# Three weight slots instead of two multiplied as h arrives, and four banks for the first block's projections

## The chip, the cores and the metric

The kernel runs on one core of a Trainium2 chip. Its time is device time in microseconds (us) from the start to the end of the program. The engines are named as the profile does: PE (TensorE, matmuls; PEld is its weight load), DVE (VectorE), ACT (ScalarE), POOL (GpSimd) and SP (SyncE, which here only issues transfers; SPq is its queue of issues).

## The reference

The input x has 512 positions of 1024 features. Two layers of a first block are followed by two layers of a second block, all in float32.

```python
def first_block(x, ...):                       # two layers of this
    h = rmsnorm(x, g[0]); x = x + 0.5 * rmsnorm(swiglu(h, gate0, up0, down0), g[1])
    h = rmsnorm(x, g[2]); x = x + rmsnorm(token_mixer(h, w_in, w_out, ...), g[3])
    h = rmsnorm(x, g[4]); x = x + 0.5 * rmsnorm(swiglu(h, gate1, up1, down1), g[5])

def second_block(x, ...):                      # two layers of this
    proj = x @ w_in
    mix = concatenate([hgrn2_mixer(...), nsa_mixer(...)]) @ w_out
    x = layer_norm(ALPHA * x + mix, ln1_g, ln1_b)
    ffn = (silu(x @ w_gate) * (x @ w_up)) @ w_down
    x = layer_norm(ALPHA * x + ffn, ln2_g, ln2_b)
```

swiglu(h) is (silu(h @ gate) * (h @ up)) @ down, with an inner width of 2816. token_mixer projects h to 24 slots of columns, runs dilated, differential and stick-breaking attention over them, and multiplies by w_out. hgrn2_mixer and nsa_mixer are a gated recurrence and a sparse attention. The mixers themselves are not touched by the change.

## The kernel before

Activations lie transposed: a tile of 128 features by 512 positions is a chunk, and h has eight of them. Each product is made in three matmuls of reduced precision, because weights and activations are split into a coarse part and the rest (hH and hL for h, wH and wL for weights): hH with wH, hL with wH, hH with wL (`product`, L241 to L247).

**Weight slots.** The weights come in slots of 128x1024, and every slot of a projection is eight chunks, so 24 matmuls of 128x512 into one bank of PSUM. SP loads the slots in a fixed order into a ring of two buffers (`load`, L250). ACT copies a slot to its coarse part (`hi`, L274, instruction L281), which waits for the transfer and for PE to be done with slot n-2, whose buffers of wH and wL it takes over (`slots_done`). POOL makes the rest (`lo`, L283, instruction L289). PE waits for the rest with `landed`. Besides the two buffers there is one spare, spareH and spareL, which lies over the end of the FFN's activations guL and is free outside the down projection. It holds slot n+2 of the stages listed in `spares`. Its `hi` doesn't wait for PE.

**Joints.** At the end of a stage the result is normalised and the next h is made chunk by chunk. ACT makes the root of the mean square (`act_root`, L349 and L351). DVE then works through `dve_post` (L392): `scaled` (L381) multiplies by the gain and the root, `moved` (L388) adds to x, and `rest` (L374) makes hL, once ACT has made hH (`act_split`, L353; instruction L364, and L366 for the squares). The second block's layer norm has the same chain with `act_ln` and with other instructions for `scaled` and `moved`. PE starts the next stage's first two slots n and n+1 in `pair_of` (L406): for each chunk it waits for h, and multiplies that chunk with both slots. Slot n+2, the spare, follows whole, and then slot n+3, n+4 and so on. Where the new h is itself to be normalised, the squares are added up by one long DVE reduction (`sum_x_squares`, L323), and PE turns the sum into the statistics (`pe_stat_in`, L341, and L339 where columns are wanted) behind slot n+2.

There are such joints, in each layer of the first block, from the first FFN to the projections, from the mixer's output to the second FFN, and from the second FFN to the next layer; in each layer of the second block from the mixer's output to the FFN and from the FFN to the next layer. That makes ten. The end of each layer starts the next one: its first two slots are multiplied within the layer that ends, and the next layer begins with slot n+2. The last layer does the same, and its products are not used. For the very first layer a prologue does this, in which PE also makes a bias table with eight matmuls (L1085, the flips).

**Between layers** there is a barrier for all engines; semaphores are then cleared and set to the counts in `found`, which say what has been done in advance. SP issues the transfers of the new layer's small parameters first (L1136 in the first block, L1873 in the second), then the weights.

**Order.** Each engine runs its own list of instructions, written out by hand, in the order of its function; nothing is reordered. The functions are `pe_ffn`, `pe_proj_T` (the projections whose result is transposed; its banks are used in turn, and DVE or ACT empties them, counted in `tp_free`), `act_silu`, `act_down` and `act_ffn`, `pool_silu`, `pool_down`, `pool_ffn`, and the blocks of the layers. `los` and `act_hi` are loops of `lo` and `hi` over slots. `act_y` squares a tile of the down projection's result for the norm.

Of the kernel before, what the change touches and what calls it, by code (L numbers as in the profile page):

```python
# [71 lines left out]
def build(nc, t):  # L72
    ctx = ExitStack()
    with ctx:
# [331 lines left out]
        def pair_of(eng, n, h0, banks=(0, 2)):  # L406

            landed(eng, n + 1)
            for kc in range(KD):
                eng.wait_ge(h_ready, h0 + kc + 1)  # L410
                for u, out in enumerate(bank[b][:, :] for b in banks):
                    mm = product(eng, out, n + u, kc * P, (kc + 1) * P, hH[:, kc, :], hL[:, kc, :],
                                 kc == 0, kc == KD - 1)
                    if kc == KD - 1:
                        mm.then_inc(slots_done, 1)

        def pe_ffn(eng, c, n0, h0, free, stat=None):


            def slot(i, k, u, per=0):  # L420
                n = n0 + 2 * k + u
                landed(eng, n, i, 4)
                for kc in range(KD):
                    mm = product(eng, bank[k + 2 * u][:, :], n, kc * P, (kc + 1) * P,
                                 hH[:, kc, :], hL[:, kc, :], kc == 0, kc == KD - 1, per)
                mm.then_inc(slots_done, 1)

            if n0:
                eng.wait_ge(g_free, KF * c + 1)
                pair_of(eng, n0, h0)  # L430
            eng.wait_ge(g_free, KF * c + 2)
            slot(0, 1, 0)
            if stat is not None:
                pe_stat_in(eng, stat)
            slot(0, 1, 1)
            with eng.Fori(1, KF // 2) as i:
                for k in range(2):
                    eng.wait_ge(g_free, i * 2 + (KF * c + k + 1))
                    for u in range(2):
                        slot(i, k, u, 4)  # L440
            n1 = n0 + 2 * KF

            def down(m, i=0, per=0, first=False):
                free(eng, m, i, per)
                kc = 0
                for s, tiles_ in enumerate(DOWN):
                    n = n1 + 3 * m + s
                    landed(eng, n, i, 3 * per)
                    for b in range(tiles_):
                        if first and kc in (0, KF - 2, KF - 1):  # L450

                            eng.wait_ge(g_free, KF * (c + 1) + 2 - (2, 1, 0)[(0, KF - 2, KF - 1).index(kc)])
                        mm = product(eng, bank[4 + m % 2][:, :], n, b * P, (b + 1) * P,
                                     guH[:, kc, :], guL[:, kc, :], kc == 0, kc == KF - 1)
                        kc += 1
                    mm.then_inc(slots_done, 1)

            down(0, first=True)
            down(1)
            with eng.Fori(0, 3) as i:  # L460
                down(2, i, 2)
                down(3, i, 2)
# [33 lines left out]
        def act_silu(eng, c, n0, stat=None):  # L496
# [11 lines left out]

            if n0:
                hi(eng, n0 + 2)  # L510
            hi(eng, n0 + 3)
# [13 lines left out]
        def pool_silu(eng, n0):  # L525
            for k in range(0 if n0 else 1, 4):
                lo(eng, n0 + 2 + k)
# [4 lines left out]
        def act_down(eng, n1, take):  # L532
# [8 lines left out]
            for m in (KD - 2, KD - 1):  # L541
                for s in range(3):
                    hi(eng, n1 + 3 * m + s + 2, WIDE)
                take(m, 0, 0)

        def pool_down(eng, n1):
# [6 lines left out]
        def act_ffn(eng, c, r, n0, q):  # L553


            act_silu(eng, c, n0, q)
            act_down(eng, n0 + 2 * KF, lambda m, i, per: act_y(eng, r, n0 + 2 * KF, 3, m, i, per))
            act_root(eng, q + 1, EPS_RMS)

        def pool_ffn(eng, n0):  # L560
            pool_silu(eng, n0)
            pool_down(eng, n0 + 2 * KF)

        def dve_ffn(eng, c, n0, scaled):
# [30 lines left out]
        T_BANKS = (0, 2)  # L595
        V_BANKS = ((3, 4, 5, 6), (7, 4, 5, 6))

        def pe_proj_T(eng, n0, a, z, banks, h0=None, stat=None):
# [3 lines left out]
            if h0 is not None:  # L602
                pair_of(eng, n0, h0, banks[0:2])
                j = a + 2
            for j in range(j, z):
# [7 lines left out]
                mm.then_inc(slots_done, 1)  # L613
                if stat is not None and j == 2:
                    pe_stat_in(eng, stat, columns=True)

        def dve_proj_T(eng, n0, scales):

            for j, f in enumerate(scales):
                eng.wait_ge(slots_done, n0 + j + 1)  # L620
                eng.scalar_tensor_tensor(projT[:, j, :], bank[j % 3][:, :], f, rs,
                                         ALU.mult, ALU.mult).then_inc(tp_free, 1)

        def act_proj_T(eng, n0, a, z, place, scale, forget):


            for j in range(a, z):
                n = n0 + j - a
                eng.wait_ge(slots_done, n + 1)
                p = place(j)  # L630
                eng.activation(projT[:, p, :], bank[T_BANKS[j % 2]][:, :], ACT.Copy, scale=scale(p)).then_inc(tp_free, 1)
                if n:
# [364 lines left out]
        def pe_out(eng, n0, free, made):  # L997
# [11 lines left out]
            for m in range(KD):  # L1009
# [4 lines left out]

        found = {"slot_in0": 32, "slot_in1": 32, "w_hi": 3, "w_lo": 3, "slots_done": 2, "h_hi": KD, "h_ready": KD,
                 "xsq_ready": KD, "g_free": 2, "sq_used": 2, "y_done": 2}
# [32 lines left out]
        with nc.Block() as block:  # L1049
# [27 lines left out]
            def _(pe):  # L1077
                pe.wait_ge(tab_in, 64)
                for n, c in enumerate((0, 320)):
                    pe.matmul(bank[4 + n][0:8, 0:320], rb, onehot[:, c:c + 320], start=True, stop=True).then_inc(c_out, 1)  # L1080
                pair_of(pe, 0, 0)
                pe.wait_ge(w_in1, 32)

# [48 lines left out]
        with nc.Fori(0, DEPTH) as layer:  # L1132
            with nc.Block() as block:
# [18 lines left out]
                def _(pe):  # L1152
                    pe_ffn(pe, 0, n_ffn0, 0, rms_free(0), stat=0)
                    pe_stat_out(pe, 0)
                    pe_proj_T(pe, n_in, 0, 16, (0, 1, 2), h0=8, stat=1)
                    pe.wait_ge(r_steps, 1)
# [8 lines left out]
                    pe_stat_out(pe, 2)  # L1165
                    pair_of(pe, n_next, 24)

                @block.scalar
                def _(act):
                    act_ffn(act, 0, 0, n_ffn0, 0)  # L1170
                    act.wait_ge(par_in, 64)
                    act_split(act, 0, gcol[:, 16:24], True)
                    act_hi(act, n_in + 2, 2)
                    act_root(act, 2, EPS_RMS)
# [9 lines left out]
                    for m in range(KD):  # L1184
                        act_y(act, 1, n_out, 1, m)
                        hi(act, n_out + m + 2)
                    act_root(act, 3, EPS_RMS)
                    act_split(act, 8, gcol[:, 32:40], True)
                    act_ffn(act, 1, 2, n_ffn1, 4)
                    act_split(act, 16, gnext, True)  # L1190
                    hi(act, n_next + 2)

# [43 lines left out]
                def _(pool):  # L1236
                    pool_ffn(pool, n_ffn0)
                    los(pool, n_in + 2, n_out + 2)
                    pool_diff(pool)
                    los(pool, n_out + 2, n_ffn1 + 2)  # L1240
                    pool_ffn(pool, n_ffn1)
                    lo(pool, n_next + 2)

# [625 lines left out]
        with nc.Fori(0, DEPTH) as layer:  # L1869
            with nc.Block() as block:  # L1870
# [24 lines left out]
                def _(pe):  # L1895
                    pe_proj_T(pe, n_in2 + 2, 2, 4, T_BANKS)
                    pe_proj_N(pe, n_in2 + 4, (1, 3, 4, 5))
# [17 lines left out]
                    pe_layer_norm(pe, 1)  # L1915
                    pair_of(pe, n_next2, 16)

                @block.scalar
                def _(act):
# [19 lines left out]
                    for m in range(KD):  # L1939
                        hi(act, n_out2 + m + 2)  # L1940
                    act_ln(act, 0)
                    act_split(act, 0, None, False)
                    act_silu(act, 0, n_ffn2)
                    act_down(act, n_ffn2 + A, lambda m, i, per: None)
                    act_ln(act, 1)
                    act_split(act, 8, None, False)
                    hi(act, n_next2 + 2)

# [29 lines left out]
                def _(pool):  # L1978
                    los(pool, 3, n_out2 + 2)
                    pool_hgrn(pool)  # L1980
                    los(pool, n_out2 + 2, n_ffn2 + 2)
                    pool_ffn(pool, n_ffn2)
                    lo(pool, n_next2 + 2)

# [184 lines left out]
```

## Time and profile before

| | |
|---|---|
| time, median of 3 runs | 3957.86 us (3957.15 to 3958.45) |
| the profiled execution's own time | 3952.53 us |
| span of that execution | 3950.7 us |
| granted TensorE clock over the span | 0.95 |
| busy share of the span | PE 92%, PEld 72%, DVE 40%, POOL 36%, ACT 31% |

The span runs from the first to the last instruction. In the rows further down a timeline row gives the start of an instruction (us from the span's start), its duration, engine, line, operation, output and input; in square brackets how long the engine had stood idle before it and what released it. Instructions of a kind that follow each other directly are put in one row, with their count in the trace behind the x. The granted clock is a share of full speed: 1.00 is 2.4 GHz and 0.50 is 1.2 GHz.

### The profile page before, as it was taken

To read this page: it belongs to the slowest core of one execution; us is meant where nothing else is said; L and a number is where in the kernel's file an instruction comes from. 1 tells how busy PE (TensorE), PEld (TensorE's weight loads), DVE (VectorE), ACT (ScalarE), POOL (GpSimd) and SP (SyncE) were. 2 spreads that over 40 slices of the span, in tenths; PEclk is the share of its full clock that TensorE was granted. 3 is DMA by queue.
4 is the path that set the end of the run, shared out by engine and by line. 5 is a ranking of instruction groups with operands and counts; after the bars stand their busy time and mean duration, and the time that the engine had idled before them with its cause. 6 is when DMAs were issued, how large, how long until landed. Compare 5 with 4: busy or idle time off the path is not lost. (4 is left out here: it accounts for less than half of the span.)

```text
span 3950.7 us, 45486 instructions
## 1 busy us (share of the span) xinstructions
PE 3642.5 (92%) x16148; PEld 2842.8 (72%) x16148; DVE 1598.1 (40%) x2540; ACT 1244.3 (31%) x2098; POOL 1432.5 (36%) x615
## 2 busy tenths in 40 slices
PE   8999988999989999988999898789999897789998
PEld 5888764688868887746888676556888675458886
DVE  4441335444244423254543325734330329533322
ACT  2222245322232222353222333443222342632222
POOL 3444320244434443302444334203444244014443
PEclk9999997999999999979999999889999999799999
DMA  4223310222222233201222321002223220012332
GB/s 146 96 93 99 107 59 0 64 96 96 96 77 96 95 98 105 80 1 43 96 96 95 114 80 39 33 17 76 98 94 98 97 82 1 33 43 91 98 97 87
DMA packets 85524, 307.14 MB, mean 78 GB/s; under 512 B 11109, under 2 KB 11749, under 8 KB 83854
## 3 DMA queue, kind: packets, MB, share of 16 engines
q1 hardware_dynamic: 85390, 305.38, 23.4%
q8 instruction: 80, 1.31, 0.1%
q14 instruction: 54, 0.44, 0.0%
HBM read 301.13 MB, written 4.21 MB: 77 GB/s over the span
## 5 line engine op out<-in xcount | busy, mean ns | idle before, releaser
L289 POOL TENSOR_TENSOR wL<-ring,wH 128x1024 fp32r<-128x1024 f32 x536 | 1307.0, 2438 | 2009.7 <-ACT wH L281 2009.7
L245 PE MATMUL bank<-hH,wH 128*128 128x512 f32 x2816 | 1115.8, 396 | 88.6 <-DVE hL L374 46.5
L246 PE MATMUL bank<-hL,wH 128*128 128x512 f32 x2816 | 1108.5, 394 | 0.0
L247 PE MATMUL bank<-hH,wL 128*128 128x512 f32 x2816 | 1107.3, 393 | 0.0
L281 ACT ACTIVATE wH<-ring 128x1024 fp32r<-128x1024 f32 x536 | 563.3, 1051 | 1364.3 <-PE bank L247 1167.5
L245 PEld LDWEIGHTS bank<-hH,wH 128*128 128x128 f32 x2816 | 536.7, 191 | 220.3 <-issue 66.6
L247 PEld LDWEIGHTS bank<-hH,wL 128*128 128x128 f32 x2816 | 536.4, 190 | 113.5
L246 PEld LDWEIGHTS bank<-hL,wH 128*128 128x128 f32 x2816 | 537.2, 191 | 112.1 <-issue 1.0
L245 PE MATMUL bank<-guH,wH 128*128 128x512 f32 x1056 | 410.8, 389 | 0.0
L246 PE MATMUL bank<-guL,wH 128*128 128x512 f32 x1056 | 410.8, 389 | 0.0
L247 PE MATMUL bank<-guH,wL 128*128 128x512 f32 x1056 | 410.8, 389 | 0.0
L246 PEld LDWEIGHTS bank<-guL,wH 128*128 128x128 f32 x1056 | 198.2, 188 | 41.2
L245 PEld LDWEIGHTS bank<-guH,wH 128*128 128x128 f32 x1056 | 198.2, 188 | 41.2
L247 PEld LDWEIGHTS bank<-guH,wL 128*128 128x128 f32 x1056 | 198.2, 188 | 40.9
L585 DVE CAST guH<-gfull 128x512 f32 x132 | 213.1, 1614 | 19.6 <-DVE gfull L583 4.1
L578 DVE TENSOR_TENSOR gfull<-bank,work 128x512 f32<-128x512 f32 x88 | 60.8, 690 | 379.9 <-PE bank L247 379.9
L318 DVE TENSOR_TENSOR acc<-acc,work 128x512 f32<-128x512 f32 x36 | 66.4, 1845 | 338.1 <-ACT work L480 338.1
L587 DVE TENSOR_TENSOR guL<-gfull,guH 128x512 f32 x132 | 190.5, 1443 | 16.2
L507 ACT ACTIVATE work<-work 128x512 f32<-128x512 f32 x88 | 55.6, 632 | 424.1 <-DVE work L575 423.9
L583 DVE TENSOR_TENSOR gfull<-work,bank 128x512 f32<-128x512 f32 x44 | 30.3, 688 | 297.7 <-PE bank L247 284.6
L1825 DVE SCALAR_TENSOR_TENSOR yT<-xT,bank 128x512 f32<-128x512 f32 (+1 forms) x32 | 22.0, 688 | 276.3 <-PE bank L247 276.3
L655 PE MATMUL bank<-wH,hH 128*128 128x512 f32 (+1 forms) x320 | 119.2, 373 | 5.7 <-POOL wL L289 3.7
(231 smaller groups left out, 3795.9 us busy)
## 6 DMA issues: line engine op xcount, KB each, us to landing
ring<-in_w SPq DMA_DIRECT2D x376, 512.0 KB, 3.3
ring<-in_down SPq DMA_DIRECT2D x96, 448.0 KB, 3.1
ring<-in_down SPq DMA_DIRECT2D x48, 512.0 KB, 3.3
ring<-in_next SPq DMA_DIRECT2D x16, 512.0 KB, 3.3
mix<-in_table SPq DMA_DIRECT2D x2, 2560.0 KB
mix<-bias SPq DMA_DIRECT2D x2, 2048.0 KB
ring<-in_vg SPq DMA_DIRECT2D x8, 280.0 KB, 2.8
xT<-in_xT SPq DMA_DIRECT2D x4, 512.0 KB, 7.0
```

What stands on the lines that cost most here:

```text
L245: eng.matmul(out, a, hi, start=first, stop=False)
L246: eng.matmul(out, a, lo, start=False, stop=False)
L247: return eng.matmul(out, b, hi, start=False, stop=last)
L281: eng.activation(parts_of(n, per)[0][:, 0:width], ring[:, n % NSLOT, 0:width], ACT.Copy).then_inc(w_hi, 1)
L289: eng.tensor_tensor(l[:, 0:width], ring[:, n % NSLOT, 0:width], h[:, 0:width], ALU.subtract).then_inc(w_lo, 1)
L318: eng.tensor_tensor(acc, acc, sq[:, m % 2, :], ALU.add).then_inc(sq_used, 1)
L507: eng.activation(tmp[:, k, :], src, ACT.Silu).then_inc(silu_ready, 1)
L578: eng.tensor_tensor(full, up, rs, ALU.mult).then_inc(gsteps, 1)
L583: eng.tensor_tensor(full, tmp[:, k, :], up, ALU.mult).then_inc(gsteps, 1)
L585: eng.tensor_copy(at_h, full).then_inc(gsteps, 1)
L587: eng.tensor_tensor(at_l, full, at_h, ALU.subtract).then_inc(g_free, 1)
L655: eng.matmul(out, x, a, start=(kc == 0), stop=False)
```

## The change

At every joint three slots are now multiplied chunk by chunk, in a new `three_of`, which waits for the spare's rest (`landed(n + 2)`) before its first matmul. To have the spare ready by then, its `hi` stands right behind the root and ahead of `act_split`. The last `hi` of the down projection, which loads slot n+1 of the next stage, stands behind the last `act_y` instead of ahead of it. The statistics of the squares (`pe_stat_in`) come right behind the three slots.

The layers no longer begin with slot n+2, since it has been multiplied in the layer before (`found` has three slots done), and so the prologue multiplies slot 2, as a whole slot, behind its pair and ahead of the flips. The first block's transposed projections go through four banks in turn (0 to 3) instead of three, and its value projections through banks 4 to 7 both times. In the second block the projections begin with slot 3, and the third one is emptied from bank 1.

```diff
+        def three_of(eng, n, h0, banks=(0, 2, 1)):
+
+            landed(eng, n + 2)
+            for kc in range(KD):
+                eng.wait_ge(h_ready, h0 + kc + 1)
+                for u, out in enumerate(bank[b][:, :] for b in banks):
+                    mm = product(eng, out, n + u, kc * P, (kc + 1) * P, hH[:, kc, :], hL[:, kc, :],
+                                 kc == 0, kc == KD - 1)
+                    if kc == KD - 1:
+                        mm.then_inc(slots_done, 1)
...
         def pe_ffn(eng, c, n0, h0, free, stat=None):
...
             if n0:
-                eng.wait_ge(g_free, KF * c + 1)
-                pair_of(eng, n0, h0)
+                eng.wait_ge(g_free, KF * c + 2)
+                three_of(eng, n0, h0)
             eng.wait_ge(g_free, KF * c + 2)
-            slot(0, 1, 0)
             if stat is not None:
                 pe_stat_in(eng, stat)
             slot(0, 1, 1)
...
-            if n0:
-                hi(eng, n0 + 2)
             hi(eng, n0 + 3)
...
         def pool_silu(eng, n0):
-            for k in range(0 if n0 else 1, 4):
+            for k in range(1, 4):
                 lo(eng, n0 + 2 + k)
...
             for m in (KD - 2, KD - 1):
-                for s in range(3):
+                for s in range(3 if m < KD - 1 else 2):
                     hi(eng, n1 + 3 * m + s + 2, WIDE)
                 take(m, 0, 0)
+            hi(eng, n1 + B + 1, WIDE)
...
             act_root(eng, q + 1, EPS_RMS)
+            hi(eng, n0 + FFN_SLOTS + 2)
...
             pool_down(eng, n0 + 2 * KF)
+            lo(eng, n0 + FFN_SLOTS + 2)
...
-        V_BANKS = ((3, 4, 5, 6), (7, 4, 5, 6))
+        V_BANKS = ((4, 5, 6, 7), (4, 5, 6, 7))
...
             if h0 is not None:
-                pair_of(eng, n0, h0, banks[0:2])
-                j = a + 2
+                three_of(eng, n0, h0, banks[0:3])
+                j = a + 3
+                if stat is not None:
+                    pe_stat_in(eng, stat, columns=True)
...
-                if stat is not None and j == 2:
-                    pe_stat_in(eng, stat, columns=True)
...
-                eng.scalar_tensor_tensor(projT[:, j, :], bank[j % 3][:, :], f, rs,
+                eng.scalar_tensor_tensor(projT[:, j, :], bank[j % 4][:, :], f, rs,
...
-        found = {"slot_in0": 32, "slot_in1": 32, "w_hi": 3, "w_lo": 3, "slots_done": 2, "h_hi": KD, "h_ready": KD,
+        found = {"slot_in0": 32, "slot_in1": 32, "w_hi": 3, "w_lo": 3, "slots_done": 3, "h_hi": KD, "h_ready": KD,
...
                 pair_of(pe, 0, 0)
+                landed(pe, 2)
+                for kc in range(KD):
+                    mm = product(pe, bank[1][:, :], 2, kc * P, (kc + 1) * P, hH[:, kc, :], hL[:, kc, :],
+                                 kc == 0, kc == KD - 1)
+                mm.then_inc(slots_done, 1)
                 pe.wait_ge(w_in1, 32)
...
-                    pe_proj_T(pe, n_in, 0, 16, (0, 1, 2), h0=8, stat=1)
+                    pe_proj_T(pe, n_in, 0, 16, (0, 1, 2, 3), h0=8, stat=1)
...
-                    pair_of(pe, n_next, 24)
+                    three_of(pe, n_next, 24)
...
                     act_split(act, 0, gcol[:, 16:24], True)
-                    act_hi(act, n_in + 2, 2)
+                    act_hi(act, n_in + 3, 1)
...
                     act_root(act, 3, EPS_RMS)
+                    hi(act, n_ffn1 + 2)
                     act_split(act, 8, gcol[:, 32:40], True)
                     act_ffn(act, 1, 2, n_ffn1, 4)
                     act_split(act, 16, gnext, True)
-                    hi(act, n_next + 2)
...
-                    pe_proj_T(pe, n_in2 + 2, 2, 4, T_BANKS)
+                    pe_proj_T(pe, n_in2 + 3, 3, 4, T_BANKS)
+                    pe.wait_ge(tp_free, 3)
...
-                    pair_of(pe, n_next2, 16)
+                    three_of(pe, n_next2, 16)
...
                     act_ln(act, 0)
+                    hi(act, n_ffn2 + 2)
                     act_split(act, 0, None, False)
                     act_silu(act, 0, n_ffn2)
                     act_down(act, n_ffn2 + A, lambda m, i, per: None)
                     act_ln(act, 1)
+                    hi(act, n_next2 + 2)
                     act_split(act, 8, None, False)
-                    hi(act, n_next2 + 2)
```

How this stands on the engines is shown at three places. The first is ACT at the end of the first FFN in the first block. L281 is `hi` (x3: three slots in a row), L480 or L490 the last act_y, L349 and L351 the root, L364 and L366 the eight steps of act_split, of which the first stands here. Before:

```order
L281 ACTIVATE wH<-ring 128x1024 x3
L480 ACTIVATE work<-bank 128x512
L349 ACTIVATE work<-bank 128x512
L351 ACTIVATE work<-work 128x512
L364 ACTIVATE hH<-xT,small 128x512
L366 ACTIVATE yT<-xT 128x512
...
L281 ACTIVATE spareH<-ring 128x1024
L281 ACTIVATE wH<-ring 128x1024
```

After:

```order
L281 ACTIVATE wH<-ring 128x1024 x2
L490 ACTIVATE work<-bank 128x512
L281 ACTIVATE wH<-ring 128x1024
L349 ACTIVATE work<-bank 128x512
L351 ACTIVATE work<-work 128x512
L281 ACTIVATE spareH<-ring 128x1024
L364 ACTIVATE hH<-xT,small 128x512
L366 ACTIVATE yT<-xT 128x512
```

The spare's `hi` has moved from behind the eight steps to ahead of them, and one `hi` from ahead of the last act_y to behind it. The `lo` that follows each of them on POOL keeps its place in POOL's own row.

The second place is PE at the same joint, from the last chunk of h to the first matmul of slot n+3; L339 and L341 are the statistics. Before:

```order
L247 MATMUL bank1<-hH_51,wL_55 128x512
L245 MATMUL bank2<-hH_51,spareH_62 128x512
...
L247 MATMUL bank2<-hH_51,spareL_63 128x512
L339 MATMUL bank7<-mats_58,acc_68 128x1 x4
L341 MATMUL bank6<-acc_68,mats_58 128x512
L245 MATMUL bank0<-hH_51,wH_54 128x512
```

After:

```order
L245 MATMUL bank1<-hH_51,wH_54 128x512
L246 MATMUL bank1<-hL_52,wH_54 128x512
L247 MATMUL bank1<-hH_51,wL_55 128x512
L245 MATMUL bank2<-hH_51,spareH_62 128x512
L246 MATMUL bank2<-hL_52,spareH_62 128x512
L247 MATMUL bank2<-hH_51,spareL_63 128x512
L339 MATMUL bank7<-mats_58,acc_68 128x1 x4
L341 MATMUL bank6<-acc_68,mats_58 128x512
L245 MATMUL bank3<-hH_51,wH_54 128x512
```

Between the last matmul on slot n+1 and the statistics 24 matmuls on the spare stood before; three stand there now. Slot n+3 goes to bank 3 instead of bank 0.

The third place is PE from the prologue into the first layer; L1085 or L1101 are the flips, the branches are the ends of the blocks. Before:

```order
L247 MATMUL bank2<-hH_51,wL_55 128x512
L1085 MATMUL bank6<-mix_69 128x512
L1085 MATMUL bank7<-mix_69 128x512
...
L1132 UNCONDITIONAL_BRANCH
L1151 UNCONDITIONAL_BRANCH
L245 MATMUL bank1<-hH_51,spareH_62 128x512
L246 MATMUL bank1<-hL_52,spareH_62 128x512
```

After:

```order
L247 MATMUL bank1<-hH_51,spareL_63 128x512
L1101 MATMUL bank6<-mix_69 128x512
L1101 MATMUL bank7<-mix_69 128x512
...
L1148 UNCONDITIONAL_BRANCH
L1167 UNCONDITIONAL_BRANCH
L341 MATMUL bank6<-acc_68,mats_58 128x512
L245 MATMUL bank3<-hH_51,wH_54 128x512
```

Slot 2 has moved from behind the layer's start to ahead of the flips, and the layer starts with the statistics.

## Rows read from the trace of the kernel before

**Rows 1.** The page: busy time by engine, and a group (busy us, mean ns, idle).

```profile
PE 3642.5 (92%) x16148; PEld 2842.8 (72%) x16148; DVE 1598.1 (40%) x2540; ACT 1244.3 (31%) x2098; POOL 1432.5 (36%) x615
...
L289 POOL TENSOR_TENSOR wL<-ring,wH 128x1024 fp32r<-128x1024 f32 x536 | 1307.0, 2438 | 2009.7 <-ACT wH L281 2009.7
```

**Rows 2.** Timeline of the first layer's joint from the first FFN to the projections.

```profile
400.62 0.75 DVE L381 SCALAR_TENSOR_TENSOR work<-yT,small,work 128x512 f32<-128x512 f32 x1 [0.51 <-ACT work L351]
...
402.02 0.74 DVE L381 SCALAR_TENSOR_TENSOR work<-yT,small,work 128x512 f32<-128x512 f32 x1
...
404.96 0.77 PE L245 MATMUL bank<-hH,wH 128*128 128x512 f32 x1 [5.66 <-DVE hL L374]
...
416.51 7.54 DVE L323 TENSOR_REDUCE acc<-yT 128x512 f32<-128x4096 f32 x1
...
417.36 2.39 POOL L289 TENSOR_TENSOR spareL<-ring,spareH 128x1024 fp32r<-128x1024 f32 x1 [17.31 <-ACT spareH L281]
...
419.80 0.50 PE L245 MATMUL bank<-hH,spareH 128*128 128x512 f32 x1 [0.92 <-POOL spareL L289]
...
425.37 0.95 PE L339 MATMUL bank<-mats,acc 128*128 128x1 f32 x8
...
429.36 0.50 PE L245 MATMUL bank<-hH,wH 128*128 128x512 f32 x1 [2.08 <-DVE mix L621]
```

**Rows 3.** Windows, PE alone: us, PE busy (matmuls), granted clock, DMA share, GB/s.

```profile
406.36:409.78 3.42, 3.42 (x9) 0.50 0.68 293
410.98:414.16 3.18, 3.18 (x15) 1.00 0.00 0
430.85:434.20 3.35, 3.35 (x9) 0.50 0.20 38
2703.50:2727.20 23.70, 23.70 (x96) 0.91 0.14 46
```

**Rows 4.** Timeline, DVE beside POOL; last a line's group (lowest/median/highest ns, first to last).

```profile
745.51 2.34 POOL L289 TENSOR_TENSOR wL<-ring,wH 128x1024 fp32r<-128x1024 f32 x1 [3.04 <-ACT wH L281]
...
747.00 1.41 DVE L381 SCALAR_TENSOR_TENSOR work<-yT,small,work 128x512 f32<-128x512 f32 x1 [0.50 <-ACT work L351]
...
L1369 DVE TENSOR_TENSOR mix<-mix x32: 554/577/2671, 2265.3 to 3120.1; 64x248 f32<-64x248 f32 x32
```

**Rows 5.** Timeline of the first layer's joint from the mixer to the second FFN.

```profile
763.55 7.56 DVE L323 TENSOR_REDUCE acc<-yT 128x512 f32<-128x4096 f32 x1
...
772.49 1.02 PE L341 MATMUL bank<-acc,mats 128*128 128x512 f32 x2
...
780.96 0.49 PE L245 MATMUL bank<-hH,wH 128*128 128x512 f32 x1 [1.96 <-DVE guL L587]
```

**Rows 6.** Timeline of the prologue and of the first layer's start.

```profile
29.19 1.02 PE L1085 MATMUL bank<-mix 128*128 128x512 f32 x2
...
41.02 7.47 DVE L323 TENSOR_REDUCE acc<-yT 128x512 f32<-128x4096 f32 x1 [2.95 <-PEq L1117]
...
41.18 0.47 PE L245 MATMUL bank<-hH,spareH 128*128 128x512 f32 x1 [4.38 <-PEq L1117]
...
48.55 1.12 PE L341 MATMUL bank<-acc,mats 128*128 128x512 f32 x2
...
57.27 0.49 PE L245 MATMUL bank<-hH,wH 128*128 128x512 f32 x1 [2.11 <-DVE guL L587]
```

**Rows 7.** Timeline at layer switches: the first, the second and the third.

```profile
1141.03 2.38 POOL L289 TENSOR_TENSOR spareL<-ring,spareH 128x1024 fp32r<-128x1024 f32 x1 [17.30 <-ACT spareH L281]
...
1146.87 0.34 SPq L1136 DMA_DIRECT2D small<-in_gains  x1
...
2269.02 1.06 ACT L281 ACTIVATE wH<-ring 128x1024 fp32r<-128x1024 f32 x1 [4.63 <-DMA ring<-in_w]
...
3095.48 0.39 PE L247 MATMUL bank<-hH,wL 128*128 128x512 f32 x1
...
3099.32 0.34 SPq L1873 DMA_DIRECT2D mix<-in_par  x1
```

More of the change, by code:

```diff
@@ L630, in act_proj_T @@
                 p = place(j)
-                eng.activation(projT[:, p, :], bank[T_BANKS[j % 2]][:, :], ACT.Copy, scale=scale(p)).then_inc(tp_free, 1)
+                eng.activation(projT[:, p, :], bank[1 if j == 2 else T_BANKS[j % 2]][:, :], ACT.Copy, scale=scale(p)).then_inc(tp_free, 1)
                 if n:
@@ L1237, in _ @@
                     pool_ffn(pool, n_ffn0)
-                    los(pool, n_in + 2, n_out + 2)
+                    los(pool, n_in + 3, n_out + 2)
                     pool_diff(pool)
-                    los(pool, n_out + 2, n_ffn1 + 2)
+                    los(pool, n_out + 2, n_ffn1 + 3)
                     pool_ffn(pool, n_ffn1)
-                    lo(pool, n_next + 2)
             with nc.Block() as block:
@@ L1980, in _ @@
                     pool_hgrn(pool)
-                    los(pool, n_out2 + 2, n_ffn2 + 2)
+                    los(pool, n_out2 + 2, n_ffn2 + 3)
                     pool_ffn(pool, n_ffn2)
-                    lo(pool, n_next2 + 2)
             with nc.Block() as block:
```

## The prediction

> **What bounds the kernel now.** I read the page first: TensorE (PE) is busy for 92% of the span, no other engine for more than 40%, and the costliest work of another engine is POOL's `lo`, 536 times 2.44 us, which waits for ACT's `hi` [rows 1]. So inside the stages PE sets the time, and a change can win only where PE stands still or runs at its low clock. Such places are the joints, where a norm ends and its h arrives chunk by chunk. I therefore read the timeline of one of them, the end of the first FFN [rows 2], and the windows for the clock in and behind it [rows 3]. At the full clock fifteen matmuls take 3.18 us (granted clock 1.00, that is 2.4 GHz; some 0.2275 us from start to start by the longer stretches), at the low one nine take 3.42 us (0.50, that is 1.2 GHz). A slot is 24 matmuls, 5.46 us at full clock.
>
> In that joint PE starts at 404.96, when the first hL lands, and runs some eleven matmuls at the low clock because it stood still for 5.66 us before. The pair's 48 matmuls need 48 x 0.2275 + 11 x 0.2 = 13.1 us, and they end at about 418.9, 13.9 us after the start. So PE hardly waits for h within the pair. It arrives every 1.9 us; a pair's chunk costs 1.37 us at full clock and 2.56 at the low one, and what was lost at the start is caught up only at the end. The idle that three slots could fill is therefore less than a microsecond, and the third slot's 5.46 us lengthens the chunk by chunk part nearly in full. What the change does win here is the wait for POOL, 0.92 us, since the spare's `lo` came late, at 417.36 [rows 2].
>
> **The change part by part.** The forecast is the sum of three effects: the h chain is disturbed, the next weight slot is late, and a slot of PE work moves across the layer switches.
>
> *POOL's `lo` in the h chain.* Before, the spare's `hi` stood behind act_split, and its `lo` (417.36 to 419.75) ran beside DVE's long reduction, which kept its 7.54 us [rows 2]. Now `hi` stands right behind the root. The root ends 0.51 us ahead of the first `scaled` (L381, 400.62) [rows 2]; with 1.05 us for `hi` and a hand-over `lo` runs from about 401.6 to 404.0, just as DVE makes the first chunks. How DVE fares beside a `lo` shows elsewhere: an L381 issued at 747.00 inside a `lo` that ran 745.51 to 747.85 took 1.41 us, not 0.74, and ended 0.56 us after it [rows 2, 4]. So the L381 of 402.02 would end near 404.6, not at 402.76, and everything behind it on DVE slips by about 1.9 us. I take 1.95 at the joints of the RMS norm and 2.15 at those of the layer norm, whose chain differs in one operation. The bounds are 0, if the two never meet, and 2.39 + 0.56 = 2.95. DVE's chain has operations back to back, so it could keep POOL out as well; but in the 32 back-to-back L1369 one took 2671 ns where the median is 577, which is POOL getting in between two of them [rows 4]. The Trainium skill says the same of who loses (SBUF — State Buffer, "Who interferes with whom": a two-input DVE instruction and a reading GpSimd instruction exclude each other, and issue order decides). By that rule a chain that always issues first would hold POOL off altogether, which is the third rival below; the L1369 row speaks against it.
>
> *The next slot at a joint.* Slot n+3 reuses the buffer of n+1. Before, n+1 was done after the pair, and its `hi` and `lo` were hidden by the spare's 5.46 us. Now n+1 ends three matmuls (0.68 us) ahead of the end of all three slots, so n+3 starts 1.05 (`hi`) + 2.39 (`lo`) + some 0.4 of hand-overs - 0.68 = 3.15 us after that end. Three slots last 72 x 0.2275 + 11 x 0.2 = 18.6 us.
> - First FFN to projections, twice: end at 404.96 + 1.95 + 18.6 = 425.5, the reduction at 426.0, so the statistics columns come at 426.1, not 425.37; n+3 at 429.0 (behind the statistics), where before it was at 429.36 because the three banks were full (2.08 us on DVE's L621) [rows 2]. The fourth bank takes that wait away. -0.4 each, -0.8.
> - Mixer out to second FFN, twice: the statistics wait for the reduction, whose end at 771.11 slips by 1.95; they came at 772.49 behind the spare slot and now come at 773.25. PE's next wait, for DVE's L587 at 780.96, hangs on them and slips alike [rows 5]. +0.76 each, +1.5.
> - Mixer out to FFN in the second block, twice: there PE runs 96 matmuls in 23.70 us without a gap [rows 3], so nothing is there to win. The start slips by 2.15 and 3.2 us of standing still are new: +5.35 each, +10.7. This is the only cover lost without anything in return.
>
> *The prologue.* Slot 2 now stands ahead of the eight flips of the bias, which began at 29.19 without waiting. They and the layer start slip by 5.46. Before, slot 2 ran from 41.18 to 48.1, hidden under the reduction (41.02 to 48.49), and the statistics came at 48.55 [rows 6]. So the move takes work from a place where it was free: +5.5. That slot 3 now starts at the low clock costs nothing, since PE waits 2.11 us for DVE at 57.27 [rows 6].
>
> *The layer switches.* All engines meet there, and the later of PE and POOL opens the next layer: POOL's `lo` ended at 1143.41 and SP's first transfer followed at 1146.87; PE's last matmul ended at 3095.87 and SP followed at 3099.32, 3.45 us in both [rows 7]. Now PE's last slot stands in front of the switch. At the two ends of first-block layers PE's end moves by 5.46 + 1.95, less 0.9 by which POOL was later than PE and 0.5 of waits within the pair: +6.0 each, +12. At the two ends of second-block layers, the second of which is the end of the program, it is 5.46 + 2.15: +7.6 each, +15.2; at the last one the products are not used by anything. What is saved behind the switches is hidden: in the first block the statistics wait for the reduction, in the second block the projections wait for the DMA of slot 4, at 2269.02 [rows 7].
>
> *Edits with no price.* POOL's order is the same. ACT's moved `hi` of slot n+1 behind the last act_y brings the root forward by up to 0.8 us, but then n+1's `lo` meets the first L381 too, and I count it as nothing. The moved statistics and the banks of the value projections change no wait that I find.
>
> *Clock.* Idle of some 2 us is followed by a stretch at the low clock, nine matmuls in 3.35 us at 430.85 [rows 3], about 1.5 us a time. Four such stretches may go with their waits, two may come with the new 3.2 us. I take -1, with bounds -6 and +5.
>
> Sum: -0.8 + 1.5 + 10.7 + 5.5 + 12 + 15.2 - 1 = +43.1 us, against an execution of 3952.5 us, so 3995.6. That execution lies 5.3 us under the median of the runs, 3957.9; I apply the same sum to the median: 4001 us.
>
> **Rivals.**
> - *No meeting of POOL and DVE.* `lo` fits in beside the chain, as beside the reduction. Then the slips of 1.95 and 2.15 fall away: the joints come to -5.2, -2.4 and +6.4, the switches to 8 and 10.9, the prologue stays: +22, 3980 us. Against it stands the 1.41 us [rows 4].
> - *The switches hide the third slot and POOL doesn't meet DVE: not slower.* If the next layer waited for DVE and ACT, not for PE, prologue and switches would cost 0, and the rest is -5.2 - 2.4 + 6.4 and -4 of clock: -5, 3953 us. It decides from the point where SP's first transfer stays put although PE ends later. SP's constant 3.45 us behind the later engine is against it.
> - *DVE keeps POOL out.* Then `lo` of n+2 ends only when the chain does, some 11 us later, and the three slots, which wait for it, start with it: ten joints, +110, 4070 us.
> - *The order of the work is as said, but nothing moves in time* (all of it within slack I overlooked): 3958.
>
> **How the numbers follow.** Forecast 0.79 with a range of its own from 3986 to 4014 (slips per joint between 1 and 2.95 us, clock -6 to +5); the first rival 0.10, the second 0.04, the third 0.04, the last 0.03. The range 3978 to 4014 takes in the forecast and the first rival. A measurement of this kernel can tell 0.2% (8 us) from no change. The second rival lies within it or just past it, so faster 0.03, same 0.05, slower 0.92.
>
> **What would show it.** In the trace after: an L381 of 2 us or more at the start of every joint beside a spare `lo`; 72 matmuls without a gap in each joint, lasting some 18.6 us; n+3 waiting about 3 us for POOL's wL in the second block's FFN; the flips and the first reduction 5.5 us later; SP's first transfer 6 to 8 us later against the joint before it. If the L381 stays at 0.74 us, the first rival holds; if three slots last 16 us, the clock term was wrong; if the layer switches keep their distance from the norm before, the largest part of the sum is wrong.

## The result and the profile after

The changed kernel takes 4000.46 us (median of 4 runs, 3996.59 to 4008.51) against 3957.51 us (3954.25 to 3958.45) for the kernel before, a ratio of 1.0113 with a 95% interval of 1.0095 to 1.013. It is slower by 43 us, where 43.1 were forecast. The profiled execution took 4001.66 us, with a span of 3999.9 us, so the two traces lie 49.2 us apart; six of these are the luck of the two executions, and the steps below share them.

Where did the time go? POOL does the same operations in the same order in both kernels, so the shift of one and the same POOL operation from trace to trace shows how far a stage has moved. Within the FFN stages the shift stands still to 0.04 us for hundreds of microseconds; it changes at the joints, at the layer switches and in the mixers. The steps, in us (the forecast's -1 for the clock has no row of its own):

| place | forecast | trace | shift after it |
|---|---|---|---|
| prologue and first layer start | +5.5 | +3.5 | 3.49 |
| first FFN to projections, twice | -0.8 | -0.6, -1.8 | |
| mixers of the first block | 0 | +2.1, -0.6 | |
| mixer to second FFN, twice | +1.5 | +0.2, +1.9 | |
| ends of the first block's layers | +12 | +5.8, +4.8 | 15.20 |
| mixers of the second block | 0 | +3.2, -2.6 | |
| mixer to FFN, second block, twice | +10.7 | +5.2, +8.3 | |
| third switch | +7.6 | +11.6 | |
| end of the program | +7.6 | +8.3 | 49.2 |

What each joint looks like now is seen in the timeline of the changed kernel at the first layer's joint from the first FFN to the projections, which answers to [rows 2]. Columns are as there.

```profile
403.11 1.42 DVE L381 SCALAR_TENSOR_TENSOR work<-yT,small,work 128x512 f32<-128x512 f32 x1 [0.51 <-ACT work L351]
404.10 2.62 POOL L289 TENSOR_TENSOR spareL<-ring,spareH 128x1024 fp32r<-128x1024 f32 x1
...
404.56 2.71 DVE L388 TENSOR_TENSOR xT<-xT,work 128x512 f32<-128x512 f32 x1
...
410.12 0.76 PE L245 MATMUL bank<-hH,wH 128*128 128x512 f32 x1 [8.35 <-DVE hL L374]
...
421.68 7.52 DVE L323 TENSOR_REDUCE acc<-yT 128x512 f32<-128x4096 f32 x1
428.67 1.06 ACT L281 ACTIVATE wH<-ring 128x1024 fp32r<-128x1024 f32 x1 [7.17 <-PE bank L247]
429.25 1.05 PE L339 MATMUL bank<-mats,acc 128*128 128x1 f32 x8
429.80 2.34 POOL L289 TENSOR_TENSOR wL<-ring,wH 128x1024 fp32r<-128x1024 f32 x1 [23.08 <-ACT wH L281]
```

The spare's `lo` runs at 404.10 to 406.72, and DVE's `moved` (L388), issued inside it at 404.56, ends at 407.27, 0.55 us after it. PE stands still for 8.35 us before its first matmul, not 5.66. At the four joints of the layer norm it is the second `scaled` (L381) that waits in this way. Its group here; before, its longest took 1405 ns:

```profile
L381 DVE SCALAR_TENSOR_TENSOR work<-yT,small,work x80: 736/744/2836, 403.1 to 3978.7; 128x512 f32<-128x512 f32 x80
```

Then ACT stands idle for 7.17 us until PE is done with slot n+1, and `hi` of slot n+3 starts at 428.67, 0.6 us ahead of the end of all three slots.

At the joints to the second block's FFN, where the kernel before ran 96 matmuls without a gap [rows 3], PE now waits for that slot. First its timeline rows at both joints, then windows of the changed kernel (us, PE busy, granted clock, DMA share, GB/s):

```profile
2743.99 0.76 PE L245 MATMUL bank<-hH,wH 128*128 128x512 f32 x1 [3.05 <-POOL wL L289]
...
3606.66 0.51 PE L245 MATMUL bank<-hH,wH 128*128 128x512 f32 x1 [3.04 <-POOL wL L289]
```

```profile
432.92:435.91 2.99, 2.99 (x8) 0.50 0.55 175
2726.50:2740.50 14.00, 14.00 (x63) 1.00 0.00 0
2744.55:2746.69 2.14, 2.14 (x7) 0.50 0.67 230
3151.79:3156.44 4.65, 4.65 (x14) 0.63 0.36 113
```

Three slots end at full clock (2726.50 to 2740.50), and behind the new wait the clock is at its low level again (2744.55 to 2746.69). The same shows behind the statistics at the projections' joint (432.92) and, for most of the stretch, behind the third switch (3151.79).

At the switches the rows of the changed kernel that answer to [rows 7] are these, first and third switch:

```profile
1153.38 0.39 PE L247 MATMUL bank<-hH,spareL 128*128 128x512 f32 x1
...
1157.20 0.34 SPq L1152 DMA_DIRECT2D small<-in_gains  x1
...
3128.84 0.39 PE L247 MATMUL bank<-hH,spareL 128*128 128x512 f32 x1
...
3132.68 0.34 SPq L1888 DMA_DIRECT2D mix<-in_par  x1
...
3151.79 0.47 PE L666 MATMUL bank<-wH,hH 128*128 128x512 f32 x1 [2.80 <-POOL wL L289]
```

SP's first transfer comes 3.43 and 3.45 us after PE's last matmul, just as it came 3.46 and 3.45 us after the later engine before.

### The profile page after: what moved, and what is told of

The parts are those of the page before. It is cut to its first block and busy times, and to the rows that moved or that the text cites. A ratio compares the mean times of both kernels' runs of the same rounds, so it can differ in the third digit from the quotient of the medians.

```text
span 3999.9 us, 45532 instructions
## 1 busy us (share of the span) xinstructions
PE 3654.0 (91%) x16172; PEld 2854.8 (71%) x16172; DVE 1623.8 (41%) x2540; ACT 1244.1 (31%) x2098; POOL 1433.9 (36%) x615
## 5 line engine op out<-in xcount | busy, mean ns | idle before, releaser
L281 ACT ACTIVATE wH<-ring 128x1024 fp32r<-128x1024 f32 x536 | 563.2, 1051 | 1405.6 <-PE bank L247 1180.8
L666 PE MATMUL bank<-wH,hH 128*128 128x512 f32 (+1 forms) x320 | 120.5, 377 | 9.0 <-POOL wL L289 7.0
```

What stands on the lines that cost most here:

```text
L281: eng.activation(parts_of(n, per)[0][:, 0:width], ring[:, n % NSLOT, 0:width], ACT.Copy).then_inc(w_hi, 1)
L666: eng.matmul(out, x, a, start=(kc == 0), stop=False)
```

## The experiments

The theory has three causes: POOL's `lo` in DVE's chain, the late slot n+3, and a slot of work moved ahead of the barriers; the four banks work against them. Three runs take one cause out of the changed kernel, three put one part alone into the kernel before. Ratios are to the kernel before, run on the same chip; 0.001 is 4 us.

**The late slot n+3, taken out.** In `three_of` of the changed kernel:

```diff
-                for u, out in enumerate(bank[b][:, :] for b in banks):
+                for u, out in enumerate(bank[b][:, :] for b in banks[0:2]):
...
+            for kc in range(KD):
+                mm = product(eng, bank[banks[2]][:, :], n + 2, kc * P, (kc + 1) * P, hH[:, kc, :], hL[:, kc, :],
+                             kc == 0, kc == KD - 1)
+            mm.then_inc(slots_done, 1)
```

> The changed kernel with one thing undone: three_of multiplies slots n and n+1 chunk by chunk and slot n+2 whole behind them, so that slot n+1 is done 5.5 us earlier and n+3's hi and lo run beside slot n+2. The early hi of the spare, the four banks and the work moved across the layer switches stay. Theory (the late slot n+3 is one of three causes): the standing still ahead of n+3 goes, about 3.2 us at the two joints to the second block's FFN and 1 to 2 us at the two joints to the projections, nothing at the others: about -9 against the changed kernel, 3991 us (3987 to 3996). Rival (taking three slots per chunk fills waits for h, and this is a gain that the other costs hide): the same or slower than the changed kernel, 4000 to 4008 us.

Measured: 3982.57 us, ratio 1.0066 (1.0052 to 1.008). That is 18 us under the changed kernel, the theory's side, but twice its size. By the shifts the joints to the second block's FFN now cost +0.7 and +3.4, not +5.2 and +8.3, so the wait is worth 4.5 and 5.0 us there: 3.05 us of standing still and the rest the low clock behind it. The projections' joints give 2.8 and 1.5 us. The remaining four or so lie in the mixers and at the last two layer ends, where the change has no such wait; 2.8 us at those two ends are luck (last section). The clock is what the expectation left out: in the whole trace 176 matmuls of `product` start 0.40 to 0.45 us after one another, at the low clock, in the changed kernel, and 142 in this one. At 0.2 us each that is 6.8 us.

The rival has a grain of truth, though. At the joints of the RMS norm the three slots, chunk by chunk, are quicker than pair and slot. PE's first and last matmul at the first switch, in the changed kernel and then in this one:

```profile
1135.47 0.77 PE L245 MATMUL bank<-hH,wH 128*128 128x512 f32 x1 [8.35 <-DVE hL L374]
...
1153.38 0.39 PE L247 MATMUL bank<-hH,spareL 128*128 128x512 f32 x1
```

```profile
1131.61 0.77 PE L245 MATMUL bank<-hH,wH 128*128 128x512 f32 x1 [8.35 <-DVE hL L374]
...
1150.58 0.39 PE L247 MATMUL bank<-hH,spareL 128*128 128x512 f32 x1
```

17.91 us against 18.97, so 1.06 us at this joint. Over the six joints of the RMS norm it is 0.24 to 1.24 us, 0.8 in the mean: this is what the change was able to win by filling waits for h.

**POOL's `lo` of the spare, made short.** In the changed kernel:

```diff
             h, l = parts_of(n, per)
+            if per == 0 and n in spares and n > 2:
+                width = 16
...
             a, b = (v[:, c0:c1] for v in parts_of(n, per))
+            if per == 0 and n in spares and n > 2:
+                b = a
```

> The changed kernel, where at the joints POOL's lo of the spare slot writes 16 columns instead of 1024, and the third matmul of each product with that slot reads spareH in place of spareL: the rest of the spare slot's weights is left out, the number of matmuls is the same. Theory (POOL's lo holds up DVE's chain at each joint): the L388 that lasts 2.7 us falls to about 0.7, h arrives 2 us earlier at ten joints, and all of it is on the path: about -20 against the changed kernel, 3980 us (3975 to 3985). Rival (PE's chunk by chunk part is bound by its own matmuls, and the delay of h is hidden by the statistics or by the reduction): less than -5, 3996 to 4001 us.

Measured: 3979.8 us, ratio 1.0061 (1.0048 to 1.0075), 20.7 us under the changed kernel, as the theory has it. The groups of `moved` in the kernel before, in the changed one and in this one (lowest/median/highest ns; L392 is the same line here):

```profile
L388 DVE TENSOR_TENSOR xT<-xT,work x48: 680/684/693, 401.4 to 2245.6; 128x512 f32<-128x512 f32 x48
```

```profile
L388 DVE TENSOR_TENSOR xT<-xT,work x48: 675/683/2712, 404.6 to 2257.6; 128x512 f32<-128x512 f32 x48
```

```profile
L392 DVE TENSOR_TENSOR xT<-xT,work x48: 681/686/695, 404.7 to 2245.9; 128x512 f32<-128x512 f32 x48
```

Same instruction, same place in DVE's row, and the 2712 ns come and go with POOL's operation beside it. The same holds for `scaled` at the layer norm's joints (L385 here), and PE's wait for the first chunk of h shows what it is worth: PE's first row at a joint of either kind, in this kernel and, for the layer norm, in the changed one.

```profile
L385 DVE SCALAR_TENSOR_TENSOR work<-yT,small,work x80: 742/747/1415, 403.2 to 3956.2; 128x512 f32<-128x512 f32 x80
```

```profile
408.21 0.76 PE L247 MATMUL bank<-hH,wH 128*128 128x512 f32 x1 [6.33 <-DVE hL L378]
...
2707.05 0.77 PE L247 MATMUL bank<-hH,wH 128*128 128x512 f32 x1 [5.19 <-DVE hL L376]
```

```profile
2722.66 0.76 PE L245 MATMUL bank<-hH,wH 128*128 128x512 f32 x1 [7.28 <-DVE hL L372]
```

The wait falls from 8.35 to 6.33 us at six joints and from 7.28 to 5.19 at four, 20.5 us together.

**The layer ends and the prologue, undone.** The changed kernel with `three_of` at the six joints within layers only:

```diff
-        found = {"slot_in0": 32, "slot_in1": 32, "w_hi": 3, "w_lo": 3, "slots_done": 3, "h_hi": KD, "h_ready": KD,
+        found = {"slot_in0": 32, "slot_in1": 32, "w_hi": 3, "w_lo": 3, "slots_done": 2, "h_hi": KD, "h_ready": KD,
...
-                    three_of(pe, n_next, 24)
+                    pair_of(pe, n_next, 24)
...
-                    three_of(pe, n_next2, 16)
+                    pair_of(pe, n_next2, 16)
```

with slot n+2 back at the start of `pe_ffn` and of the second block's projections, the spare's `hi` at the layer ends back behind `act_split`, and slot 2 out of the prologue.

> The changed kernel with the layer ends and the prologue as before (slot n+2 at the start of the next layer, the spare's hi behind act_split there, three_of only at the six joints within layers). Theory (a slot of work moved ahead of the barrier is the largest part): what prologue, three switches and the end of the program gained in length goes, by the two traces 3.5 + 6 + 5 + 11 + 8 us, about -33: 3967 us (3962 to 3973); what is left over the kernel before comes from the joints to the second block's FFN. Rival (the switches cost what POOL and DVE cost at any joint, 2 us each): -10, 3990 us.

Measured: 3966.36 us, ratio 1.0033 (1.0022 to 1.0044): 34 us under the changed kernel, 32 by the ratios. The theory holds; some three quarters to four fifths of the loss belong to the prologue and the layer ends, although only four of the ten joints are there. That includes what the early spare costs at these four.

**A slot over the switch, alone.** The kernel before, with slot n+2 of the next layer multiplied whole behind the pair:

```diff
+        def third(eng, n):
+            landed(eng, n)
+            for kc in range(KD):
+                mm = product(eng, bank[1][:, :], n, kc * P, (kc + 1) * P, hH[:, kc, :], hL[:, kc, :],
+                             kc == 0, kc == KD - 1)
+            mm.then_inc(slots_done, 1)
...
                     pair_of(pe, n_next, 24)
+                    third(pe, n_next + 2)
```

and the same behind the pairs of the second block's layer ends and of the prologue, with the starts of the layers as in the changed kernel.

> The kernel before with another part alone: slot n+2 of the next layer is multiplied, whole, behind the pair at the end of the layer that ends (and in the prologue behind its pair, ahead of the flips), and the next layer starts without it; the spare's hi stays behind act_split, the order at the joints within layers and the banks stay as before. Theory (work moved ahead of the barrier is paid there and saves nothing behind it): the four layer ends get longer by about 5.5 us each (5.46 for the slot, 0.9 for the wait for its lo, less 0.9 by which POOL was later than PE at two of them), the prologue by 3.5, and the first slot behind the barrier starts at the low clock, 1 to 2 us at the second block's layers: +27 against the kernel before, about 3982 us (3975 to 3988). Rival (the barrier is set by other engines, or the next layer gets shorter by the slot it no longer has): 0 to +6, 3954 to 3960 us.

Measured: 3984.29 us, ratio 1.0062 (1.0049 to 1.0075), 26.8 us over the kernel before: the theory's 27. Its third switch, PE's last matmul and SP's first transfer:

```profile
3119.86 0.39 PE L247 MATMUL bank<-hH,spareL 128*128 128x512 f32 x1
...
3123.71 0.34 SPq L1883 DMA_DIRECT2D mix<-in_par  x1
```

Again 3.46 us. The barrier follows PE, and nothing behind it gets shorter.

**The early spare, alone.** The kernel before, with the spare's `hi` right behind the root at all ten joints, for instance:

```diff
                     act_ln(act, 0)
+                    hi(act, n_ffn2 + 2)
                     act_split(act, 0, None, False)
```

> The kernel before with one part of the change alone: the spare's hi right behind the root, so that POOL's lo of slot n+2 runs while DVE makes the first chunks, at all ten joints; PE's order (pair, then slot n+2 whole), the banks and the layer switches stay as before. Theory (lo holds up DVE's chain by 2.0 to 2.7 us): h starts 2 us later at every joint, and the wait of 0.9 us ahead of slot n+2 goes, so about +1.1 per joint: +11 against the kernel before, about 3965 us (3960 to 3971), with an L388 or L381 of 2.7 us in each joint. Rival (the chain has slack, only the saved wait counts): -9, 3945 us.

Measured: 3971.94 us, ratio 1.0039 (1.0024 to 1.0054), 14.4 us over the kernel before, a microsecond above the theory's range and far from the rival. At eight of its ten joints it is `scaled` (L381) that waits for `lo`, 2836 ns at the most, at the other two L388, 2711 ns at the most. So even where the earlier spare saves its own wait of 0.9 us, the delay of h costs more.

**Four banks, alone.** The kernel before with

```diff
-        V_BANKS = ((3, 4, 5, 6), (7, 4, 5, 6))
+        V_BANKS = ((4, 5, 6, 7), (4, 5, 6, 7))
...
-                eng.scalar_tensor_tensor(projT[:, j, :], bank[j % 3][:, :], f, rs,
+                eng.scalar_tensor_tensor(projT[:, j, :], bank[j % 4][:, :], f, rs,
...
-                    pe_proj_T(pe, n_in, 0, 16, (0, 1, 2), h0=8, stat=1)
+                    pe_proj_T(pe, n_in, 0, 16, (0, 1, 2, 3), h0=8, stat=1)
```

> The kernel before with the four banks alone: transposed projections of the first block in banks 0 to 3 in turn, value projections in 4 to 7, nothing else. Theory: at the two joints to the projections slot n+3 no longer waits 2.08 us for DVE to empty a bank, and the stretch at the low clock behind that wait (about 1.5 us) goes: -4 to -7 against the kernel before, 3952 us. Rival (DVE's first evacuations set the pace of the next slots anyway, so the wait only moves to slot n+4): no change, 3957 us.

Measured: 3949.18 us (11 runs), ratio 0.998 (0.9971 to 0.999). This beats both kernels, by 5 to 8 us against the kernel before. Behind the statistics PE goes straight on with slot n+3, and at full clock; timeline and window of this kernel:

```profile
425.56 1.10 PE L341 MATMUL bank<-acc,mats 128*128 128x512 f32 x2
426.10 0.79 PE L245 MATMUL bank<-hH,wH 128*128 128x512 f32 x1
```

```profile
426.73:432.00 5.27, 5.27 (x25) 1.00 0.00 0
```

Before, PE waited here 2.08 us for DVE [rows 2] and then ran at the low clock [rows 3]. By the shifts the two joints to the projections get 4.0 and 3.8 us shorter, so the gain lies where it was expected; the length of this trace as a whole says nothing on it, since it is the slowest of the 11 executions. In the changed kernel this gain is there too, but the late slot n+3 and the delay of h eat it up.

The parts nearly add up. A slot over the switches +27, the early spare +14, the late slot +18 and the banks -5 make 54; the whole is 43. They overlap a little: the early spare also takes the wait for `lo` from the slot over the switch (0.91 us at the two ends of first-block layers). The microsecond or less that the chunk by chunk order wins at each RMS joint is in the 18 already, since that run takes it out as well. Where the rest goes stays open; it is within the intervals, which are some 5 us wide on each side of every part.

## Why the prediction was right, step by step

**POOL in DVE's chain: right, in mechanism and size.** Forecast was an operation on DVE that ends 0.56 us after `lo`, a slip of 1.95 to 2.15 us at ten joints. The first L388 at the projections' joint ends 0.55 us after it, and so does the operation that waits at each of the ten joints. The sign that was named, an L381 of 2 us or more at every joint, came at the four layer norms; at the six RMS joints it is the L388 just ahead of that one. DVE's chain from its first `scaled` to the reduction went from 15.89 us (400.62 to 416.51) [rows 2] to 18.57 us (403.11 to 421.68): 2.7 us, of which `lo` of slot n+1 beside the first L381 is 0.67. That last meeting was foreseen and counted against the earlier root, which came 1.0 us earlier within its stage; neither was run alone. The rival in which POOL and DVE don't meet, and the one in which DVE keeps POOL out, fall with the row of 2712 ns: POOL got in behind the first operation, and one operation waited for it.

**The work over the switches: right.** The forecast for the four ends, 27.2 us, and the prologue, 5.5, stands against 30.5 and 3.5 in the trace and 26.8 us in all where the slot alone was moved. The rival in which the switches hide the third slot falls with SP's first transfer: it comes 3.43 to 3.67 us behind the later of PE and POOL at every switch of all eight traces, and that is PE wherever the slot was moved. Two terms were mis-sized. The prologue lost 2 us less than forecast: the flips slipped by 4.4 us, not 5.5, since nine instead of twelve matmuls ran at the low clock ahead of them, and behind the first wait for DVE, [rows 6], the clock now stays up (0.70 in the kernel before and 1.00 in the changed one, in the stretches below). And the third switch cost 4 us more, 1.3 of them luck (last section). The chunk by chunk part has eleven matmuls at the low clock where the pair had six, some 1 us, which is luck as well. And the first projection behind the switch (L666) now starts after a wait, at a granted clock of 0.63 (14 matmuls in 4.65 us), where it ran at full clock before (L655 there, 21 in 4.65 us): its first 24 matmuls take 18.0 us instead of 16.5. The wait alone doesn't do that. In the three other kernels that leave the layer ends as they were PE waits there too, 1.6 to 2.4 us, and the 24 matmuls take 16.5 us; of the four kernels with the slot moved, three take 18.0 to 19.3. The windows behind that first wait for DVE and behind the third switch in the kernel before, and then the first of the two in the changed kernel:

```profile
57.39:60.89 3.50, 3.50 (x12) 0.70 0.45 150
3118.16:3122.81 4.65, 4.65 (x21) 1.00 0.33 113
```

```profile
62.50:66.00 3.50, 3.50 (x16) 1.00 0.46 150
```

**The late slot n+3: right in mechanism, too small.** Forecast were 3.2 us of waiting at the second block's FFN, and 3.05 and 3.04 came. But the step's price was the wait alone. The low clock behind it, five matmuls 0.43 us apart at 2744.55 and eight at the second of these joints, belongs to it, and with it the step is 4.5 to 5.0 us a joint. Taken out at all joints it gave 18 us, or 15 without the luck. The low clock was put into the clock term with two such stretches, against four that should go.

**Clock: wrong as a step, small as a sum.** It was to give back 1 us, because four stretches would go and two would come. The waits for a bank did go, but stretches at the low clock stand at the same two joints, now behind the statistics (432.92 at the first), and new ones at the second block's FFN and behind the third switch. Over the whole trace it comes out even: of the matmuls of `product`, 180 ran at the low clock before and 176 in the changed kernel, 0.8 us less, and the first projection behind the third switch loses 1.6. The mean clock, 0.942 against 0.95, says less than it seems to: the clock is at its low level for 71 us more in all, but in 49 of them PE stands still.

**Idle within the pair: right in size, not in its reason.** "Less than a microsecond" is there to be filled, said the prediction; it was 0.8 us in the mean at the RMS joints. Three slots took 17.7 to 18.7 us there, from the first start to the last, where 18.6 were counted, with six to eleven matmuls at the low clock where eleven were. But PE did wait for h within the pair: at all six of these joints the pair of the kernel before took 13.5 us, whether six of its matmuls ran at the low clock or eleven, so the arrival of h set its length.

That the sum came out within a microsecond of the measured difference is luck: the prologue, the projections' joints and the first block's layer ends were 1.4 to 2 us too dear, the second block's FFN joints and the third switch 2.8 and 4 too cheap, the mixers were put at nothing, and the two traces differ by six more than the medians. The side, and that the switches are the largest of the three causes, are what the runs confirm. POOL's `lo` (14 to 21 us) and the late slot (18) can't be told apart in size, where the forecast had the late slot far smaller.

## What to carry to other kernels

Before work is moved to where an engine seems to wait, count what stood there for free: here slot n+2 hid the conversion of slot n+3 at the joints and itself lay under a reduction behind the barrier, and both covers were given up for less than a microsecond of idle and a wait of 0.9. Here an operation of POOL on two SBUF operands was free beside a long reduction of DVE (7.54 us with it, 7.52 without), and cost 2.0 of its 2.6 us beside a chain of short two-operand operations that the critical path runs through. A new wait of 2 to 3 us on TensorE cost half as much again at the second block's FFN, for the matmuls at the low clock behind it; not every wait of that length did (those of 1.6 to 2.4 us behind the third switch were followed by full clock).

## What the runs showed that was not expected

The statistics of the second block's layer norm are sixteen matmuls that wait for ACT and DVE. In different layers and kernels, with the same order of work, they take some 7.7, 9.2 or 10.5 us. Here the first such stretch in the kernel before and in the changed one, in windows over their length:

```profile
2687.71:2698.27 10.56, 10.56 (x16) 0.71 0.16 50
```

```profile
2706.16:2715.37 9.21, 9.21 (x16) 0.83 0.20 58
```

The granted clock was 0.71 in the one and 0.83 in the other. Counted from the last `lo` of the stage, the root starts some 12.1 us later in 20 of the 32 stretches of the eight traces, 13.4 in eight and 10.6 in four, in no order that follows the edits, and each of the four places shows at least two of these values. So a single layer-norm joint can't be compared from trace to trace to better than 1.3 us. Corrected for this the two joints to the second block's FFN cost 6.5 and 6.9 us in the changed kernel, not 5.2 and 8.3; the third switch has 1.3 us of this luck in its 11.6, and the end of the program 1.6 in its 8.3. The start on a new h has a like spread: at the four layer norms of the changed kernel, behind the same wait of 7.28 us, 7, 11, 11 and 7 matmuls run at the low clock, 0.2 us lost on each. The mixers moved by up to 4.8 us either way from trace to trace, in kernels that left them alone; why was not tried.
